# A hybrid decoder step: cross attention woven between dense tiles with eight memory buffers, and unread products in TensorE's stops

**Profile.** How to read it: one execution, slowest core, us unless ns; L and a number is a source line. 1 busy time by engine, 2 the same in 40 slices (tenths; PEclk the granted TensorE clock), 3 DMA queues, 4 the chain that set the end, 5 groups by cost and what they waited for, 6 DMA issues and landing times.

```text
span 2023.2 us, 30515 instructions
## 1 busy us (share of the span) xinstructions
PE 1817.5 (90%) x11758; PEld 1500.7 (74%) x11758; DVE 641.2 (32%) x1266; ACT 309.0 (15%) x601; POOL 80.5 (4%) x107
## 2 busy tenths in 40 slices
PE   6999998759889869999999999977798996899995
PEld 5888886539768648888888888854686874688884
DVE  3111256565351313111221112565635403211112
ACT  1110013422100211110011100233211003021100
POOL 0000000003000000000000000000300000000000
PEclk9999999968699979999999999989768998999998
DMA  5444642620064635444434455437001573444432
GB/s 191 147 149 179 228 142 90 195 89 25 6 229 149 226 133 186 151 149 156 156 126 145 156 181 193 149 98 234 3 23 68 218 263 118 151 145 145 181 115 78
DMA packets 70641, 291.58 MB, mean 144 GB/s; under 512 B 8209, under 2 KB 41170, under 8 KB 41730
## 3 DMA queue, kind: packets, MB, share of 16 engines
q1 hardware_dynamic: 62786, 238.18, 34.3%
q0 software_dynamic: 7600, 50.59, 6.7%
q10 hardware_dynamic: 144, 1.32, 0.2%
HBM read 281.47 MB, written 8.59 MB: 143 GB/s over the span
## 4 chain that ended last, share of the span: by engine, by line
PE 78%; DVE 8%; DMA 5%; SPq 4%; issue 3%; ACT 2%; DVEq 0%; POOL 0%; POOLq 0%; ACTq 0%
PE bank L356 73%; PE bank L860 4%; SPq L425 3%; DVE arena L1411 3%; DMA arena<-in_mem_v 2%; DMA ring_c<-in_blocks 1%; ACT arena L1174 1%; PE bank L359 1%; DMA arena<-in_mem_k 1%; DVE ring_a L1541 1%; DVE arena L1448 1%; DVE arena L1426 1%; DVE hT L1420 0%; DVE ring_a L1411 0%; DVE sq L1411 0%
## 5 line engine op out<-in xcount | busy, mean ns | idle before, releaser
L356 PE MATMUL bank<-hT,ring_a 128*128 128x264 f32 x2816 | 630.3, 387 | 18.5 <-DVEq L97 18.2
L356 PEld LDWEIGHTS bank<-hT,ring_a 128*128 128x128 f32 x2816 | 536.4, 191 | 111.0 <-issue 18.9
L356 PE MATMUL bank<-arena,ring_b 128*128 128x264 f32 x1408 | 314.3, 386 | 5.1 <-DVE arena L1475 5.1
L356 PE MATMUL bank<-arena 64*64 64x64 f32 (+6 forms) x4112 | 240.0, 304 | 83.5 <-DMA arena<-in_mem_v 28.4
L356 PEld LDWEIGHTS bank<-arena,ring_b 128*128 128x128 f32 x1408 | 267.2, 190 | 52.3 <-issue 6.8
L356 PEld LDWEIGHTS bank<-arena 64*64 64x64 f32 (+3 forms) x4112 | 171.3, 137 | 143.2 <-issue 79.3
L356 PE MATMUL bank<-hT,ring_c 128*128 128x264 f32 x832 | 194.8, 392 | 12.1 <-DVE hT L1411 5.5
L356 PEld LDWEIGHTS bank<-hT,ring_c 128*128 128x128 f32 x832 | 158.2, 192 | 46.5 <-issue 8.4
L356 PE MATMUL bank<-arena,ring_c 128*128 128x264 f32 (+1 forms) x768 | 174.1, 389 | 7.8 <-DMA ring_c<-in_blocks 6.1
L356 PEld LDWEIGHTS bank<-arena,ring_c 128*128 128x128 f32 x768 | 147.6, 193 | 33.0 <-DMA ring_c<-in_blocks 6.9
L1174 ACT ACTIVATE arena<-bank 128x512 f32<-128x512 f32 (+5 forms) x204 | 89.2, 437 | 378.6 <-PE bank L356 324.4
(11 more groups left out here) (135 smaller groups left out, 1010.6 us busy)
## 6 DMA issues: line engine op xcount, KB each, us to landing
ring_a<-in_ffn_gu SPq DMA_DIRECT2D x88, 1024.0 KB, 4.8
ring_c<-in_blocks SPq DMA_DIRECT2D x58, 1024.0 KB, 5.0
ring_b<-in_ffn_down SPq DMA_DIRECT2D x32, 1408.0 KB, 6.0
arena<-in_pages SPq DMA_DIRECT2D x192, 144.0 KB, 2.5
arena<-in_mem_k POOLq DMA_DIRECT2D x16, 1024.0 KB, 7.4
arena<-in_mem_v POOLq DMA_DIRECT2D x16, 1024.0 KB, 5.6
ring_c<-in_pages SPq DMA_DIRECT2D x48, 144.0 KB, 2.5
small<-in_small POOLq DMA_DIRECT2D x2, 1792.0 KB, 7.0
```

The lines of the kernel that those rows point to most:

```text
L356: return nc.tensor.matmul(out, lhsT, rhs, start=start, stop=stop)
```

**Old kernel.**

| | us |
|---|---|
| median of 3 runs | 2031.46 |
| fastest and slowest | 1996.11, 2033.66 |
| profiled execution: its own time | 2025.16 |
| profiled execution: span | 2023.2 |
| PE busy in the span | 1817.5 (90%) |
| DVE, ACT, POOL busy | 641.2, 309.0, 80.5 |

**Reference program.**

```python
def memory_cross_attend(h, mem_k, mem_v, w_q, w_o):
    B, T, _ = h.shape
    q = (h @ w_q).reshape(B, T, MEM_HEADS, MEM_HEAD_DIM)
    s = jnp.einsum('bthd,bmhd->bhtm', q, mem_k).astype(jnp.float32) * (MEM_HEAD_DIM ** -0.5)
    pr = jax.nn.softmax(s, axis=-1).astype(mem_v.dtype)
    return jnp.einsum('bhtm,bmhd->bthd', pr, mem_v).reshape(B, T, D_MODEL) @ w_o

    def step(S, inp):
        r_t, w_t, k_t, v_t, kk_t, b_t = inp
        S_kk = jnp.einsum('bhvk,bhk->bhv', S, kk_t)
        S = S * w_t[:, :, None, :] - S_kk[..., None] * b_t[:, :, None, :] + v_t[..., None] * k_t[:, :, None, :]
        return S, jnp.einsum('bhvk,bhk->bhv', S, r_t)
```

**Change tried.** Four things change.

1. **Buffers.** `mem_k` and `mem_v` go; there are eight slots, one for each sample: two in `ring_b`, two in `ring_a`, four in the arena (`mem_far`). A sample's values take the slot of its keys once these have been used.
2. **Queues.** SP issues keys 0 to 3 behind the second block of w_out: 0 and 1 behind `operands_ready` 2, 2 and 3 behind `so_ready` and the fourth store. GpSimd issues keys 4 to 7 behind `rwkv_ready` 4, the memory behind `rwkv_mixed` as before, and each sample's values behind its `mem_k_used`. The stores of K and V follow the values.
3. **Order of `cross()`.** Key tile n is followed by the key products of sample n, tiles 5 and 6 also by the prompt's scores 0 and 1; scores 2 and 3 follow the last key tile. Between the value tiles stand the prompt's transposes (behind tiles 1 to 4), the samples' transposes (4) and value products (two samples behind 5, two behind 6, four behind 7). The prompt's outputs and the output transposes alternate. Scores use banks 4, 5, 0, 1; value tiles banks 2, 3. The eviction of V moves from VectorE to ScalarE.
4. **Unread products.** `keep_warm(times)` multiplies `ones` with 264 columns of constants into bank 7, which nothing reads: 4 while the joining waits for its weights, 10 before `rwkv()`'s first wait, 2 before each of the waits for `z_out` of the chunks 1 to 3, 2 behind the chunks. The chunks' sums all use bank 6.

```diff
+        def mem_slot(b):
+            home = (ring_b[:].rearrange("p u k n -> p (u k n)") if b < 2 else
+                    ring_a[:].rearrange("p u g k n -> p (u g k n)"))
+            return home[:, KD * NM * (b % 2):KD * NM * (b % 2 + 1)] if b < 4 else mem_far[:, b - 4, :]
+        SCORE_BANKS = (4, 5, 0, 1)
...
+                    if n == C_OUT + 1:
+                        for b in range(4):
+                            if b == 0:
+                                sp.wait_ge(*signal("operands_ready").at(2))
+                            if b == 2:
+                                sp.wait_ge(*signal("so_ready").at(1))
+                                sp.wait_ge(*signal("stored").at(4))
+                            signal(f"mem_k_loaded{b}").by(
+                                sp.dma_start(mem_slot(b), t["mem_k"][layer, b].rearrange("p a b -> p (a b)")))
...
+                wait_apart(pool, signal("rwkv_ready").at(4))
+                for b in range(4, NS):
+                    signal(f"mem_k_loaded{b}").by(
+                        pool.dma_start(mem_slot(b), t["mem_k"][layer, b].rearrange("p a b -> p (a b)")))
                 wait_apart(pool, signal("rwkv_mixed").at(NJ))
                 signal("mem_loaded").by(pool.dma_start(memg, t["mem"]))
...
-                wait_apart(pool, signal("mix_added").at(KD))
-                for b in range(2):
-                    load_keys(b)
-                    load_values(b)
+                for b in range(NS):
+                    wait_apart(pool, signal("mem_k_used").at(b + 1))
+                    signal(f"mem_v_loaded{b}").by(
+                        pool.dma_start(mem_slot(b), t["mem_v"][layer, b].rearrange("p a b -> p (a b)")))
...
+            def keep_warm(times):
+                for _ in range(times):
+                    mm(bank[7][:, 0:NT], ones[:], con[:, 0:NT])
...
                 signal("stats_turned").by(tp(bank[2][0:NS, P:2 * P], s_sum))
+                keep_warm(4)
                 wait_apart(pe, signal("s_weights").at(1))
...
             def rwkv():
+                keep_warm(10)
                 pe.wait_ge(*signal("omla_out").at(NJ))
                 solve()
                 chunks()
+                keep_warm(2)
                 wait_apart(pe, signal("so_loaded").at(1))
...
-                    z = bank[6 + n % 2]
+                    z = bank[6]
                     if n:
+                        keep_warm(2)
                         wait_apart(pe, signal("z_out").at(n))
...
+                for n in range(KD):
+                    pe.wait_ge(*signal("mq_out" if n < 4 else "kt_out").at(n + 5 if n < 4 else n - 3))
+                    project(C_MEMK, n, n % 4, memg, "kt_ready", NM)
+                    sample_scores(n)
+                    if n in (5, 6):
+                        prompt_scores(n - 5)
+                prompt_scores(2)
+                prompt_scores(3)
+                for n in range(8):
...
+                    if n >= 2:
+                        pe.wait_ge(*signal("v_out").at(n - 1))
+                    for k in range(KD):
+                        last = mm(bank[2 + T][:, 0:256], memg[:, k, T * P:T * P + P], wv[:, k, :], k == 0, k == KD - 1)
+                    signal("v_ready").by(last)
+                    if n == 1:
+                        pe.wait_ge(*signal("ms_rows").at(4))
+                    if 1 <= n < 5:
+                        prompt_turn(n - 1)
+                    if n == 4:
+                        sample_turns()
+                    for b in {5: (0, 1), 6: (2, 3), 7: (4, 5, 6, 7)}.get(n, ()):
+                        sample_values(b)
...
+                    if k >= 4:
+                        output_turn(k - 4)
...
-                for n in range(8):
-                    dve.wait_ge(*signal("v_ready").at(n + 1))
-                    copy(V[:, n % 2, (n // 2) * 256:(n // 2) * 256 + 256], bank[4 + n % 2][:, 0:256], "v_out")
...
+                for n in range(8):
+                    act.wait_ge(*signal("v_ready").at(n + 1))
+                    run(V[:, n % 2, (n // 2) * 256:(n // 2) * 256 + 256], bank[2 + n % 2][:, 0:256], done="v_out")
```

More of the change, by code:

```diff
@@ L346, in build @@
         m_prob_t = r.take(MH, 2, SEQ)
-        mem_k = r.take(2, KD * NM)
-        mem_v = r.take(2, 2 * D)
+        mem_far = r.take(4, KD * NM)
         m_rows = r.take(NS, NM)
@@ new lines, in cross @@
+                pe.wait_ge(*signal("v_out").at(8))
+                for k in range(KD):
+                    if k >= 4:
+                        pe.wait_ge(*signal("mo_out").at(k - 3))
+                    for mt in range(2):
+                        last = mm(bank[SCORE_BANKS[k % 4]][:, 0:SEQ], V[:, mt, k * P:k * P + P], m_prob_t[:, k // 2, mt, :],
+                                  mt == 0, mt == 1)
+                    signal("mo_ready").by(last)
+                    if k >= 4:
+                        output_turn(k - 4)
@@ L1336, in cross @@
                 root(mem_r)
-                for n in range(KD):
-                    act.wait_ge(*signal("kt_ready").at(n + 1))
-                    run(KT[:, n, :], bank[n % 4][:, 0:NM], done="kt_out")
                 def rows(n):
                     return m_rows[:, 2 * n:2 * n + 2, :].rearrange("p b m -> p (b m)")
-                for n in range(4):
-                    act.wait_ge(*signal("mem_k_used").at(2 * n + 2))
-                    run(rows(n), bank[6 + n % 2][:, 0:512], done="ms_rows")
                 def exponentials(u):
@@ L1376, in cross @@
-                for n in range(4):
-                    act.wait_ge(*signal("mo_turned").at(n + 1))
-                    for b in range(2):
-                        run(o[:, :, SEQ + 2 * n + b].rearrange("p (h t) -> p t h", t=2),
-                            bank[2 + n][:, 256 * b:256 * b + 256].rearrange("p (t h x) -> p t h x", t=2, h=MH)[:, :, :, 0],
-                            done="mo_out" if b else None)
+                    run(o[:, k, 0:SEQ], bank[SCORE_BANKS[k % 4]][:, 0:SEQ], done="mo_out")
@@ L1383, in _ @@
+                    if k >= 4:
+                        n = k - 4
+                        act.wait_ge(*signal("mo_turned").at(n + 1))
+                        for b in range(2):
+                            run(o[:, :, SEQ + 2 * n + b].rearrange("p (h t) -> p t h", t=2),
+                                bank[(2, 3, 6, 7)[n]][:, 256 * b:256 * b + 256].rearrange(
+                                    "p (t h x) -> p t h x", t=2, h=MH)[:, :, :, 0], done="mo_out" if b else None)
             where["phase"] = "before"
```

154 lines of the change are left out of this document (66 added, 88 removed).

**After the run.** Faster: a run takes 4.7% less time than it did.

The changed kernel takes **1911.06 us** (median of 4 runs, 1909.16 to 1914.1), the kernel before 2024.34 (4 runs, 1996.11 to 2033.66): a ratio of **0.9525**, 95% interval 0.9436 to 0.9614. The ratio is taken over the fast runs of both kernels, which leaves out 2031.46 and 2033.66, so it is not the quotient of the two medians (0.944). The forecast was 1918, with a range of 1896 to 1968. The profiled executions are 2025.16 and 1909.16 us long, so 116.0 us are to be explained where 107 were forecast.

A forecast was written before the change was run, and what follows sets the result against it. The prediction took TensorE's own order to bound the kernel: its stops and its time at 1.2 instead of 2.4 GHz. It summed 2025.2 - 60 - 9 - 35 - 3 = 1918 us, with a range of 1896 to 1968.

The forecast's parts named there:

- likeliest case: The forecast itself: both layers' chunks at full clock, 1918 us, chance 0.43.
- weave: Cross attention: its work placed between dense tiles removes stops and low clock in both layers; gain 60 us.
- query stage: Query projection: key and value loads no longer start beside its weight blocks, so TensorE's stops go; gain 9 us.
- chunks: Chunk stage: fills in the 1.03 us stops keep the clock at 1.00 instead of 0.50; gain 35 us in both layers.
- joining: Sample joining before the solve: fills bring the clock back; gain 3 us, 1.5 in each layer.
- value tile 2: Woven value stage: its bank waits for ScalarE, at most 1 us; some 11 us of chain against 12 of TensorE.
- Loads at nothing: Key stage: eight values and four blocks arrive, 12.6 MB at 282 GB/s, costed at nothing.
- best end of the range: Chunks: the clock stays at 1.00, 17 us less in each layer; the worst end was 3.1 us paid per layer.
- solve's row: The solve before the chunks: quarter-array products without stops held clock 1.00 for 28.6 us, taken as guide for the chunks.
- Rival 2: The clock falls in both layers' chunks and the fills only cost: 1964 us, chance 0.25.
- Rival 1: The clock holds in one layer's chunks alone: 1938 us, chance 0.18.
- Rival 3: The loads bind: blocks of the key and value stages land late, about 30 us per layer: 1978 us, chance 0.07.

The follow-up runs named there:

- Experiment 11: The changed kernel with all eight samples' keys loaded late, behind `mix_added`, on GpSimd's queue: 1921.02 us, ratio 0.9598 to the kernel before.
- experiment 1: The changed kernel without any unread product; weave, eight buffers and queues stay: 1930.59 us, ratio 0.9595 to the kernel before.
- experiment 6: The changed kernel with four products of 8 columns instead of two of 264 in the chunks' stops: 1926.34 us, ratio 0.9582 to the kernel before.
- experiment 4: The changed kernel with the chunks' fill at the first of the three stops only: 1926.28 us, ratio 0.9585 to the kernel before.
- experiment 2: The kernel before with all unread products and bank 6 for all chunk sums, without the weave: 1990.14 us, ratio 0.9862 to the kernel before.
- experiment 5: The changed kernel with the chunks' fills at the second and third stops only: 1920.19 us, ratio 0.9564 to the kernel before.
- experiment 8: The changed kernel with one unread product instead of two in the chunks' stops, two still behind the chunks: 1912.32 us, ratio 0.9552 to the kernel before.
- experiment 12: The changed kernel with 28 more unread products per layer, at `cq_ready` and three places of the sample attention: 1906.24 us, ratio 0.9530 to the kernel before.

**Why the prediction was right.**

**The likeliest case came.** Both layers' chunks at full clock, no wait for loads, 1911 against 1918. Term by term, on the profiled executions:

| term | predicted | measured |
|---|---|---|
| weave and query stage | 60 + 9 | 78.2 |
| chunks | 35 | 33.8 |
| joining | 3 | 3.6 |
| sum | 107 | 115.6 (of 116.0) |

**The weave was under-priced by 9 us**, in two steps. The allowance of 3 us per layer for seams, the last hand-over and value tile 2 was not used up: the hand-over is 0.62 us instead of 0.79 and 0.89, the seams hide in the overlap of rows, and value tile 2 did not wait, where 11 us of VectorE and ScalarE against 12 us of TensorE had been called narrow. And the work itself was counted as 94.8 us and is 92.5, since the rows overlap. The counting method, work at full clock against the stretch's length, was sound; the padding was not. Loads at nothing was right too: the key stage moved 287 GB/s without a stop, for 282 forecast.

**The query stage** came as its mechanism said: 6.7 us in layer 0 (the second to fourth block follow without a stop) and about 3 in layer 1. Experiment 11, which puts the loads back, costs 10. The loads had not quite started with the block: GpSimd issued them 4 to 6 us ahead of it (587.36 to 589.04, the block at 593.79).

**The chunks**: 33.8 us by the two traces, for 35. The factor is 1.82, not 1.86: the same products were busy 36.76 and 20.18 us in experiment 1, and 1.86 had been taken from rows of another form. The best end of the range had been taken because it lay nearest to the solve's row, 28.6 us at 1.00 without stops. The row was a good guide to the outcome and a poor one to the reason: experiment 6 has no stops either, and lost the clock. Full-size fills held it and narrow ones did not, so the forecast's words "the fills are dense rows of full size" named the half of its argument that the runs bear out, and the other half came right by luck. Rival 2, the fall in both layers in spite of fills, did not occur in the change: four runs within 5 us, of which one has a trace. Rival 1, one layer alone, is what happens without fills and with a part of them (experiments 1 and 4), as the forecast had said of two layers with the same work. A fill costs a little more than was reckoned: 1.09 us to the next chunk instead of 0.91, so 0.06 us over the stop of 1.03, which is nothing in the sum.

**Rival 3's price** doesn't follow from its own terms: 8 stops of 3.15 us and half as much again are 37.8 us per layer, not 30, and the time 1994 us, not 1978. It did not occur; at 1994 us its 0.07 would not have counted as faster.

There is a correction to what the 34 us are. Without fills the clock of a layer's chunks holds in some executions (experiment 1). The profiled run of before had lost it in both layers and was one of the slower ones. **At the median of runs all fills together are worth 20 to 26 us, not the 37 (33.8 and 3.6) of the pair of profiled executions**: 19.5 by experiment 1, 25.7 by experiment 2 against its set's median of 2015.84. The 116 us are one pair of executions. A prediction from one profile would have had to ask whether that execution was typical: the spread of 1996 to 2034 in the times shown was the hint, and it was used only for the range.

**The Trainium skill** had been weighed against the change ("TensorE: Matmul & The Clock Gate", on the HAM clock gate and on oscillation), by what those two sections say: sustained activity lifts the clock, and only long idle stretches lower it. The runs don't agree for these products: stops of about 1 us were followed by 0.50, and 28.51 us busy on end did not lift it. They agree for products of full size: where the clock was low behind the chunks (experiment 6), it was full again by the end of the next sixteen rows of 264 columns.

**The joining** gave 3.6 for 3, by the way foreseen: the first fill runs slow (0.7 us late, for 1.0 forecast), and the 16 products behind gain 1.6 us.

**What stays open**: why the same instructions keep the clock in one layer or execution and lose it in another; why the fill of experiment 5 was followed by the full clock sooner than those of experiments 4 and 6; and the sixth run of experiment 8. Low clock is left in the joining, the attention (experiment 12 takes part of it back) and the start of the solve (0.66 from 446 to 456 us).

**What to carry to other kernels.**

Where the engine that bounds the kernel stops for about a microsecond between narrow or partial products, read the granted clock behind the stop before pricing the stop: here 1.03 us of waiting cost up to 17 us of slow work per layer. Two unread products of 264 columns in each such stop, in a free bank, held the clock and cut the spread of the runs as well; one did so in both profiled executions, but one of its twelve runs took 57 us more, for a reason that no trace shows; small products that only keep the engine busy did not. For stops that come from loads, buffers first (50 us), order second (25 us), and check what the earlier loads collide with.

**What the runs showed of the hardware that was not expected.**

- The clock behind a short stop is not settled by the instructions: the same 249 took 22.85 us at 1.00 in one layer and 39.42 at 0.50 in the other, in one execution. The kernel before spreads over 43 us (1992.94 to 2035.58 in one set), the change over 5; that the clock is the cause of the whole spread is argued, not shown.
- Being busy is not enough: 28.51 us without a gap at 0.50, with fills of 8 columns between the chunks.
- A fill of 2.13 us at the low clock was followed by the full clock within the next 16 rows in both layers of experiment 5, and in layer 0 of experiments 4 and 6 only some 9 us after it began.
- A 1 MB block took 9.71 us beside eight others issued in the 6.5 us before it, and 5.0 as the median of that page.
